# A two-layer hybrid diffusion block: where the 50 last modulation pieces are computed

## The chip, the cores and the metric

The kernel runs on one core of a Trainium2 chip. The metric is the device time of one execution in microseconds (us); several runs are taken and the median counts. An execution has five engines that work side by side: TensorE (PE, matmuls; PEld is its weight load), VectorE (DVE), ScalarE (ACT), GpSimd (POOL) and SyncE (SP, which here issues nearly all loads).

## The reference

Two layers are applied to 256 tokens `x` and 256 context tokens `ctx`, each of width 1024. The part that matters here is the modulation: per layer, `c_act @ w_mod[l] + b_mod[l]` with `w_mod[l]` of 1024 x 6144, for two vectors (`silu(c)` and `silu(c_ctx)`), split in six vectors of 1024.

```
mod = (c_act @ w_mod + b_mod);  sh1, sc1, g1, sh2, sc2, g2 = split(mod, 6)
h = rmsnorm(x) * (1 + sc1) + sh1;  proj = h @ w_in
y = concat(ssd(proj), attention(proj), hyena(proj))
x = x + g1 * (y @ w_out)
x = x + g2 * swiglu(rmsnorm(x) * (1 + sc2) + sh2)
```

The context tokens go through the same layer in layer 0; layer 1 needs of them only what the mixers read. Attention has 8 heads of 64 and 2 key heads; tokens see 512 keys, context tokens 256. The result is `rmsnorm(x, final_g)`.

## The kernel before, in words

Everything is float32. A weight piece is 512 KB (512 rows x 256 columns). It is loaded by SyncE in a ring of four buffers, rounded by ScalarE to `w_hi` (`round_w`, L959), the rest `w_lo` is made by VectorE (`split_w`, L1223), and TensorE takes three matmuls for each product (`block_of`, L515 to L517). A layer is a fixed order of stages, written out by hand on each engine: input projection with the SSD mixer between its pieces ("in", 30 pieces), attention by heads, Hyena mixer, output projection ("out", 12), first and second part of the feed-forward ("gu0", "down0", "gu1", "down1"). Between the mixers all engines meet at a barrier.

The modulation is cut into 48 chunks of 256 columns. The first eight are computed at the start (L472 and L593, matmuls of the same shapes as those of the others). Each of the 40 others is two pieces of 512 KB in the two buffers of `m_raw`: `mod_rows` (L481) multiplies a piece in four groups of 32 columns of the array, eight matmul records for a piece, and frees its buffer (`m_used`); after both, ScalarE copies the row out of PSUM (`copy_row`, L952), and `turn_row` (L491, four records) turns it into per-partition columns. VectorE adds the bias (`read_mod`, L1239) and makes the factors of the norm (`scale_mod`, L1245). Pieces 0 to 29 run in the input projection of layer 0, one per weight piece, between its two halves. Pieces 30 to 79 run in the feed-forward part of layer 0: `mods_in_ffn` puts pieces 30 and 31 ahead of its first matmuls, and 32 to 79 each between the two halves of a weight piece, with a turn at every second. The last chunk of layer 0 (its last gate columns) is read in "gu0"; all of layer 1's modulation is read and scaled at the start of layer 1, on VectorE, before its first normalized block (L1210).

Attention by heads: units of one head and 128 query tokens, 32 in layer 0 (16 with 512 keys, 16 with 256) and 16 in layer 1 (512 keys). In iteration i TensorE does the scores of unit i (L770, two records on 64 rows), the transposes of the probabilities of unit i-1 (L776) and probabilities times values of unit i-2 (L787); VectorE takes the row maximum (L1507) and copies the transposes (L1514), ScalarE the exponential (L1103).

SyncE's queue runs in the order in which it is written. Each weight load waits until the piece four before it is used, each modulation piece until the one two before it is used (L373). In layer 0 modulation pieces 28 to 31 stand between the last weights of the input projection and the first of the output projection (L358).

Of the kernel before, what the change touches and what calls it, by code (L numbers as in the profile page):

```python
# [51 lines left out]
RING = 4  # L52
# [33 lines left out]

MODS_FIRST, MODS_IN = 8, 15
PV_BEFORE = (0, 8 * T // P)
# [5 lines left out]


def ffn_slot(part, s):

    return s + (0, 36)[part]


def mod_rows_at(v):


    if v < 2:
        return 2 * MODS_IN + v
    return 2 * MODS_IN - 2 + v if 4 <= v < 52 else None


def mod_turn_at(v):

    if v == 2:
        return MODS_FIRST + MODS_IN
    return MODS_FIRST + MODS_IN + (v - 4) // 2 if 6 <= v <= 52 and v % 2 == 0 else None
# [45 lines left out]
def backbone(nc, x, c, ctx_in, c_ctx, w_mod, b_mod, norm1_g, w_in, ssd_conv_w, ssd_conv_b, ssd_a_log,  # L159
# [3 lines left out]
    with ExitStack() as stack:  # L163
# [189 lines left out]
        def _(sp):  # L353
# [55 lines left out]
            for l in range(DEPTH):  # L409
                for s in range(30):  # L410
                    if s >= RING or l > 0:
                        load_in(l, s)
                    if l == 0 and s >= RING:
                        load_mod(s - RING + 2)
                if l == 0:
                    for pc in range(28, 32):
                        load_mod(pc)
                g = PLAN[l, "out"][0]
                src = w_out[l].rearrange("(k p) n -> p k n", p=P)
                for s in range(12):  # L420
                    k0 = 4 * (s % 3)
                    load_w(g + s, src[:, k0:k0 + 4, (s // 3) * CW:(s // 3 + 1) * CW], 4)
                for part, (c0, n) in enumerate(FFN):
                    g = PLAN[l, f"gu{part}"][0]
                    src = w_gu[l].rearrange("(k p) n -> p k n", p=P)
                    for s in range(4 * n):
                        up, half = gate_up(part, s // 4, s % 4)
                        col = up * DFF + (c0 + s // 4) * CW
                        load_w(g + s, src[:, 4 * half:4 * half + 4, col:col + CW], 4)
                        if l == 0:  # L430
                            v = ffn_slot(part, s) - RING
                            if v >= 0 and mod_rows_at(v + 2) is not None:
                                load_mod(mod_rows_at(v + 2))
                        if l == 0 and part == 0 and s == RING:
                            load_small(1)
                    g = PLAN[l, f"down{part}"][0]
                    src = w_down[l].rearrange("(k p) n -> p k n", p=P)
                    for s in range(12):
                        k0, k1 = DOWN_ROWS[part][s % 3:s % 3 + 2]
                        load_w(g + s, src[:, 2 * c0 + k0:2 * c0 + k1, (s // 3) * CW:(s // 3 + 1) * CW], k1 - k0)  # L440
                        if l == 0:
                            v = ffn_slot(part, 4 * n + s) - RING
                            if mod_rows_at(v + 2) is not None:
                                load_mod(mod_rows_at(v + 2))
# [15 lines left out]
        def _(pe):  # L460
# [32 lines left out]

            def mods_in_ffn(v):

                if mod_turn_at(v) is not None:
                    turn_row(mod_turn_at(v))
                if v == 4:
                    p.after("mods_read")
                if mod_rows_at(v) is not None:  # L500
                    mod_rows(mod_rows_at(v))
# [65 lines left out]
            for l in range(DEPTH):  # L567
# [196 lines left out]
                for i in range(len(units) + 2):  # L764
                    if i < len(units):
                        t, u = units[i]
                        j, b = u % 2, u // 2
                        k0, keys = (0, T) if t < 2 else (L, L)
                        row = slice(64 * j, 64 * j + 64)
                        p.sig(mm(ps[:, i % 2, 0:keys], qT[row, b, t * P:(t + 1) * P], kT[row, k0:k0 + keys],  # L770
                                 start=True, stop=True), "scores")
                    if 1 <= i <= len(units):
                        t, u = units[i - 1]
                        p.after("probs_ready")
                        for kk in range(4 if t < 2 else 2):
                            last = transpose(ps[:, 2 + (i - 1) % 2, kk * P:(kk + 1) * P], prob[:, (i - 1) % 2, kk * P:(kk + 1) * P], ident)  # L776
                        p.sig(last, "probT_psum")
                    if i >= 2:
# [10 lines left out]
                        p.sig(last, "pv_done")  # L789
                p.after("o_ready", min(tiles, 2))  # L790
# [9 lines left out]
                for s in range(n // L):  # L800
# [3 lines left out]
                    p.sig(last, "spec_psum")  # L804
                    p.after("yspec_ready")
# [6 lines left out]
                for k in range(4):  # L812
                    p.after("hy_sq")
                    p.sig(mm(ps[:, STAT, 0:n], ones, hsq[:, 0:n], start=(k == 0), stop=(k == 3)), "hy_summed")
                p.barrier()
# [16 lines left out]
                for part, (c0, cnt) in enumerate(FFN):  # L832
                    g0, q0 = PLAN[l, f"gu{part}"]
                    if part == 0:
                        if l == 0:
                            mods_in_ffn(0)
                            mods_in_ffn(1)
                        h_pair(g0, q0, n)
                        if l == 0:
                            mods_in_ffn(2)  # L840
                            mods_in_ffn(3)
                    for f in range(1 - part, cnt):
                        for r in range(4):
# [6 lines left out]
                            if l == 0:  # L850
                                mods_in_ffn(ffn_slot(part, 4 * f + r))
                            block_of(i, q, 1, 4, n, h_blocks(half), half == 0, half == 1).then_inc(w_used, 1)
                    g0, q0 = PLAN[l, f"down{part}"]
                    for ch in range(4):
                        for sub in range(3):
# [7 lines left out]
                            for j in range(2):  # L863
                                last = block_of(i, q0 + ch, j, k1 - k0, n, lambda k: (f_hi[:, k0 + k, :], f_lo[:, k0 + k, :]),
                                                sub == 0, sub == 2)
                                if l == 0 and j == 0:
                                    mods_in_ffn(ffn_slot(part, 4 * cnt + 3 * ch + sub))
# [17 lines left out]
        def _(act):  # L885
# [79 lines left out]
            for l in range(DEPTH):  # L965
# [128 lines left out]
                for i in range(8 * tiles):  # L1094
# [19 lines left out]
                p.after("yhy_part", n // L)  # L1114
                for k in range(4):
# [33 lines left out]
                for part, (c0, cnt) in enumerate(FFN):  # L1149
# [6 lines left out]
                    for f in range(cnt):  # L1156
                        for r in range(4):
                            v = ffn_slot(part, 4 * f + r)
                            if l == 0 and mod_turn_at(v) is not None:
                                copy_row(mod_turn_at(v))  # L1160
# [9 lines left out]
                    for s in range(12):  # L1170
                        v = ffn_slot(part, 4 * cnt + s)
                        if l == 0 and mod_turn_at(v) is not None:
                            copy_row(mod_turn_at(v))
# [12 lines left out]
        def _(dve):  # L1186
# [90 lines left out]
            for l in range(DEPTH):  # L1277
# [258 lines left out]
                p.barrier()  # L1536

# [29 lines left out]

                g0, q0 = PLAN[l, "out"]
# [22 lines left out]
                for part, (c0, cnt) in enumerate(FFN):  # L1591
# [6 lines left out]
                    for f in range(cnt):  # L1598
                        for r in range(4):
# [6 lines left out]
                            if l == 0 and (part, f, r) == (0, 0, 3):  # L1606
                                dve.wait_ge(S["row_turned"], MODS_IN + 1)
                                read_mod(0, MODB - 2, MODB)
                                p.sig(V.memset(sm[:, 2, 15:16], 0.0), "mods_read")
# [46 lines left out]
```

## Time and profile before

| | us |
|---|---|
| median of 3 runs | 1698.27 (1693.53 to 1701.72) |
| the profiled execution: its time | 1693.52 |
| its span, first to last instruction | 1691.7 |
| TensorE busy | 1484.2 (88%) |
| VectorE busy | 689.3 (41%) |
| ScalarE busy | 529.0 (31%) |
| mean granted TensorE clock | 0.864 of full speed |

The page shows the span in 40 slices of 42.3 us. In layer 0 the input projection lies in slices 2 to 8, attention in 8 (its last part) to 11, Hyena in 12 and 13, output projection in 14 and 15, the feed-forward part in 15 to 25. A line of the order in time has start, duration, engine, line, operation, tiles and count; a count over 1 merges instructions that follow one another. In brackets stands the idle time of the engine before it, and what ended it.

### The profile page before, as it was taken

The numbers are of one execution on the slowest core, as the hardware profiler recorded it, in microseconds if no ns is written. First come the engines' busy times: TensorE is split into PE (matmuls) and PEld (weight loads), VectorE is DVE, ScalarE is ACT, GpSimd is POOL, SyncE is SP. The second block draws the span as 40 slices with busy tenths as digits, with TensorE's granted clock in tenths as the row PEclk, the third lists the DMA queues.
The fourth block names the chain that finished last, engine by engine and source line by source line (L and its number), as shares of the span: only waits on it lengthen the run. The fifth ranks groups of instructions, "written<-read, shape, count | busy, mean of one in ns | idle before, by whom it ended". The sixth has DMA issues, their size and how long they took to land.

```text
span 1691.7 us, 18898 instructions
## 1 busy us (share of the span) xinstructions
PE 1484.2 (88%) x8044; PEld 1165.1 (69%) x8044; DVE 689.3 (41%) x1048; ACT 529.0 (31%) x848; POOL 1.7 (0%) x8
## 2 busy tenths in 40 slices
PE   5799999939976598999999999779984975899997
PEld 3378887725654386777777778449873653899996
DVE  1532345563333324322222233364575323465554
ACT  4233422421130224322212222225442122444342
POOL 0000000000000000000000000000000000000000
PEclk8699999965557699999999999889996556999998
DMA  9235334320000031645455432204341000455552
GB/s 312 85 100 150 100 100 118 117 65 1 1 0 1 0 94 56 191 155 174 159 165 166 159 121 93 59 14 112 98 115 38 0 1 0 150 161 181 182 178 97
DMA packets 171472, 171.97 MB, mean 102 GB/s; under 512 B 9424, under 2 KB 169850, under 8 KB 171388
## 3 DMA queue, kind: packets, MB, share of 16 engines
q1 hardware_dynamic: 169556, 170.41, 32.5%
q8 instruction: 63, 1.03, 0.3%
q10 hardware_dynamic: 1832, 0.36, 0.1%
q14 instruction: 21, 0.17, 0.0%
HBM read 169.69 MB, written 1.05 MB: 101 GB/s over the span
## 4 chain that ended last, share of the span: by engine, by line
PE 81%; DVE 7%; ACT 4%; DMA 3%; SPq 2%; issue 1%; DVEq 0%; ACTq 0%
PE ps L515 16%; PE ps L517 15%; PE ps L516 15%; PE ps L770 5%; PE ps L787 4%; PE ps L481 3%; PE ps L776 3%; PE ps L808 2%; PE ps L747 2%; PE ps L748 1%; PE ps L749 1%; PE ps L803 1%; PE ps L606 1%; PE ps L640 1%; SPq L366 1%
## 5 line engine op out<-in xcount | busy, mean ns | idle before, releaser
L1223 DVE TENSOR_TENSOR w_lo<-w_raw,w_hi 128x1024 fp32r<-128x1024 f32 (+1 forms) x220 | 263.9, 1204 | 376.1 <-ACT w_hi L959 375.6
L515 PE MATMUL ps<-h_hi,w_hi 128*128 128x512 f32 (+1 forms) x960 | 339.9, 354 | 1.0 <-ACT gate L1168 1.0
L959 ACT ACTIVATE w_hi<-w_raw 128x1024 fp32r<-128x1024 f32 (+1 forms) x220 | 228.0, 1042 | 346.3 <-DMA w_raw<-in_w_gu_dram 131.5
L517 PE MATMUL ps<-h_hi,w_lo 128*128 128x512 f32 (+1 forms) x960 | 330.0, 344 | 0.0
L516 PE MATMUL ps<-h_lo,w_hi 128*128 128x512 f32 (+1 forms) x960 | 329.8, 344 | 0.0
L515 PEld LDWEIGHTS ps<-h_hi,w_hi 128*128 128x128 f32 x960 | 183.7, 191 | 43.8 <-issue 24.9
L515 PE MATMUL ps<-f_hi,w_hi 128*128 128x512 f32 (+1 forms) x544 | 189.3, 348 | 13.8 <-DVEq L322 13.8
L517 PEld LDWEIGHTS ps<-h_hi,w_lo 128*128 128x128 f32 x960 | 183.5, 191 | 22.0
L516 PEld LDWEIGHTS ps<-h_lo,w_hi 128*128 128x128 f32 x960 | 183.9, 192 | 19.0
L517 PE MATMUL ps<-f_hi,w_lo 128*128 128x512 f32 (+1 forms) x544 | 185.0, 340 | 0.0
L516 PE MATMUL ps<-f_lo,w_hi 128*128 128x512 f32 (+1 forms) x480 | 163.4, 340 | 0.0
L515 PEld LDWEIGHTS ps<-f_hi,w_hi 128*128 128x128 f32 x544 | 105.1, 193 | 32.3 <-issue 21.9
L517 PEld LDWEIGHTS ps<-f_hi,w_lo 128*128 128x128 f32 x544 | 104.9, 193 | 11.2
L516 PEld LDWEIGHTS ps<-f_lo,w_hi 128*128 128x128 f32 x480 | 92.9, 194 | 10.2 <-issue 1.0
L770 PE MATMUL ps<-kT,qT 64*128 64x512 f32 (+1 forms) x96 | 81.7, 996 | 1.2 <-ACT kT L1093 1.2
L747 PE MATMUL ps<-w_hi,h_hi 128*128 128x256 f32 x256 | 76.1, 297 | 0.0
L1103 ACT ACTIVATE prob<-ps,sm 128x512 f32<-128x512 f32 (+1 forms) x48 | 29.6, 616 | 147.2 <-DVE sm L1507 147.2
L787 PEld LDWEIGHTS ps<-v_nat,probT 128*128 128x128 f32 x320 | 74.0, 334 | 0.0
L787 PE MATMUL ps<-v_nat,probT 128*128 128x64 f32 x320 | 72.9, 406 | 0.0
L748 PE MATMUL ps<-w_lo,h_hi 128*128 128x256 f32 x256 | 72.9, 285 | 0.0
L749 PE MATMUL ps<-w_hi,h_lo 128*128 128x256 f32 x256 | 72.9, 285 | 0.0
L1507 DVE TENSOR_REDUCE sm<-ps 128x1 f32<-128x512 f32 (+1 forms) x48 | 28.7, 602 | 104.2 <-PE ps L770 104.2
(252 smaller groups left out, 1683.3 us busy)
## 6 DMA issues: line engine op xcount, KB each, us to landing
w_raw<-in_w_gu_dram SPq DMA_DIRECT2D x88, 512.0 KB, 3.6
m_raw<-in_w_mod_dram SPq DMA_DIRECT2D x80, 512.0 KB, 4.9
w_raw<-in_w_in_dram SPq DMA_DIRECT2D x60, 512.0 KB, 4.1
w_raw<-in_w_down_dram SPq DMA_DIRECT2D x32, 512.0 KB, 3.5
w_raw<-in_w_out_dram SPq DMA_DIRECT2D x24, 512.0 KB, 3.5
m_first<-in_w_mod_dram SPq DMA_DIRECT2D x8, 1024.0 KB, 11.8
w_raw<-in_w_down_dram SPq DMA_DIRECT2D x16, 384.0 KB, 3.1
x_nat<-in_x_dram SPq DMA_DIRECT2D x1, 1024.0 KB, 5.3
```

What stands on the lines that cost most here:

```text
L481: last = mm(ps[32 * j:32 * j + 32, MOD, CW:2 * CW], cact[:, 4 * half + j, :], m_raw[:, half, j * CW:(j + 1) * CW], start=(half == 0), stop ...
L515: mm(o, w_hi[:, i % RING, w], hi[:, 0:n], start=first and k == 0, stop=False)
L516: mm(o, w_hi[:, i % RING, w], lo[:, 0:n], start=False, stop=False)
L517: last = mm(o, w_lo[:, i % RING, w], hi[:, 0:n], start=False, stop=final and k == nk - 1)
L747: mm(o, h_hi[:, b, tok], w_hi[:, (i + half) % RING, w], start=(b == 0), stop=False)
L748: mm(o, h_hi[:, b, tok], w_lo[:, (i + half) % RING, w], start=False, stop=False)
L749: last = mm(o, h_lo[:, b, tok], w_hi[:, (i + half) % RING, w], start=False, stop=(b == KD - 1))
L770: p.sig(mm(ps[:, i % 2, 0:keys], qT[row, b, t * P:(t + 1) * P], kT[row, k0:k0 + keys], start=True, stop=True), "scores")
L776: last = transpose(ps[:, 2 + (i - 1) % 2, kk * P:(kk + 1) * P], prob[:, (i - 1) % 2, kk * P:(kk + 1) * P], ident)
L787: last = mm(o, probT[:, i % 2, kk * P:(kk + 1) * P], v_nat[:, v0 + kk, j * HD:(j + 1) * HD], start=(kk == 0), stop=(kk == nk - 1))
L959: A(w_hi[:, i % RING, w], w_raw[:, i % RING, w], ACT.Copy).then_inc(w_hi_done, 1)
L1223: TT(w_lo[:, i % RING, w], w_raw[:, i % RING, w], w_hi[:, i % RING, w].bitcast(F32), ALU.subtract).then_inc(w_lo_done, 1)
```

## The change

Pieces 30 to 79 are computed elsewhere. Pieces 30 to 61 (16 chunks) go one by one into the 32 attention units of layer 0, each behind the unit's scores, with a turn at every second unit; pieces 62 and 63 (one chunk) go into layer 0's Hyena mixer, behind each sequence's spectra; pieces 64 to 79 (8 chunks) go into the 16 attention units of layer 1. ScalarE copies the row after the exponential of every second unit, and in the Hyena mixer before the first square. SyncE loads pieces 28 and 29 behind the first two output weights, and 30 to 63 (layer 1: 64 to 79) in one block behind the fourth. VectorE reads the last of layer 0 and the first 32 blocks of layer 1 at the start of layer 0's output projection, the rest of layer 1 at the start of its Hyena mixer, and tells TensorE in each layer before the heads that it has read what stands in the PSUM bank.

```
+PIECES_ATT = (2 * MODS_IN, 2 * MODS_IN + 34)
+PIECES_HY = 2 * MODS_IN + 32
 # SyncE
-                if l == 0:
-                    for pc in range(28, 32):
-                        load_mod(pc)
 ...
                 for s in range(12):
+                    if s == RING:
+                        for pc in range(PIECES_ATT[l], PIECES_ATT[l] + (34, 16)[l]):
+                            load_mod(pc)
                     k0 = 4 * (s % 3)
                     load_w(g + s, src[:, k0:k0 + 4, (s // 3) * CW:(s // 3 + 1) * CW], 4)
+                    if l == 0 and s < 2:
+                        load_mod(28 + s)
 ...
 # TensorE, attention unit i, behind its scores
+                        pc = PIECES_ATT[l] + i
+                        if i % 2 == 0 and i >= 2:
+                            turn_row(MODS_FIRST + pc // 2 - 1)
+                        if i == 0:
+                            p.after("mods_read")
+                        mod_rows(pc)
 ...
+                turn_row(MODS_FIRST + (PIECES_ATT[l] + len(units)) // 2 - 1)
 ...
 # TensorE, Hyena, behind the spectra of sequence s, and at its end
+                    if l == 0:
+                        mod_rows(PIECES_HY + s)
 ...
+                if l == 0:
+                    turn_row(MODS_FIRST + PIECES_HY // 2)
 ...
 # TensorE, feed-forward (here of a gate or up piece)
                             block_of(i, q, 0, 4, n, h_blocks(half), half == 0, half == 1)
-                            if l == 0:
-                                mods_in_ffn(ffn_slot(part, 4 * f + r))
                             block_of(i, q, 1, 4, n, h_blocks(half), half == 0, half == 1).then_inc(w_used, 1)
 ...
 # ScalarE, attention unit i, behind its exponential; Hyena before the squares
+                    if i % 2 == 1:
+                        copy_row(MODS_FIRST + (PIECES_ATT[l] + i) // 2)
 ...
+                if l == 0:
+                    copy_row(MODS_FIRST + PIECES_HY // 2)
 ...
 # VectorE, start of layer 1
-                    read_mod(1, 0, MODB)
-                    scale_mod(1, 0)
-                    scale_mod(1, 1)
 ...
 # VectorE, before the heads; before Hyena; before the output projection
+                p.sig(V.memset(sm[:, 2, 15:16], 0.0), "mods_read")
 ...
+                if l == 1:
+                    read_mod(1, 2 * KD * 2, MODB)
+                    scale_mod(1, 1)
 ...
+                if l == 0:
+                    read_mod(0, MODB - 2, MODB)
+                    read_mod(1, 0, 2 * KD * 2)
+                    scale_mod(1, 0)
```

## Rows read from the trace of the kernel before

**Rows 1.** Page: 40 slices of 42.3 us, TensorE's busy and granted clock in tenths.

```profile
PE   5799999939976598999999999779984975899997
PEclk8699999965557699999999999889996556999998
```

**Rows 2.** Stretches: length, busy us and records by engine, granted clock, DMA share, GB/s.

```profile
381.56:451.44 69.88, 68.22 (x205) 43.61 (x205) 22.31 (x34) 12.36 (x32) 0.00 (x0) 0.50 0.00 0
451.44:494.00 42.56, 42.56 (x141) 30.38 (x141) 15.76 (x38) 9.05 (x32) 0.00 (x0) 0.50 0.00 0
692.38:999.90 307.52, 307.52 (x1633) 234.34 (x1632) 87.26 (x84) 78.75 (x91) 0.00 (x0) 1.00 0.51 164
...
34.60:40.00 5.40, 5.33 (x52) 2.52 (x56) 0.91 (x5) 0.92 (x3) 0.00 (x0) 0.50 1.05 377
40.50:43.50 3.00, 3.00 (x60) 1.45 (x48) 0.00 (x0) 1.19 (x2) 0.00 (x0) 1.00 1.10 349
52.90:60.10 7.20, 7.16 (x9) 2.44 (x8) 4.62 (x11) 1.81 (x4) 0.00 (x0) 0.50 0.02 6
```

**Rows 3.** Order in time, attention of layer 0: first transposes, a long unit, a short one.

```profile
385.29 1.12 PE L776 MATMUL ps<-c_sq,prob 128*128 128x128 f32 x4 [1.66 <-ACT prob L1103]
...
404.94 2.07 PE L770 MATMUL ps<-kT,qT 64*128 64x512 f32 x2
...
407.85 1.81 PE L787 MATMUL ps<-v_nat,probT 128*128 128x64 f32 x8
...
409.59 2.07 PE L770 MATMUL ps<-kT,qT 64*128 64x512 f32 x2
...
466.15 1.22 PE L770 MATMUL ps<-kT,qT 64*128 64x256 f32 x2
...
468.66 1.22 PE L770 MATMUL ps<-kT,qT 64*128 64x256 f32 x2
```

**Rows 4.** Order in time, feed-forward part of layer 0, between weight matmuls.

```profile
704.77 0.50 PE L491 MATMUL ps<-msel,m_row 128*128 128x2 f32 x4
705.20 0.64 PE L481 MATMUL ps<-m_raw,cact 128*32 128x256 f32 x8
...
717.59 0.50 PE L491 MATMUL ps<-msel,m_row 128*128 128x2 f32 x4
```

**Rows 5.** The same, behind the last piece: first and last of 15 weight matmuls.

```profile
1002.62 0.39 PE L517 MATMUL ps<-h_hi,w_lo 128*128 128x512 f32 x1
...
1005.80 0.39 PE L516 MATMUL ps<-h_lo,w_hi 128*128 128x512 f32 x1
```

**Rows 6.** Order in time, end of layer 0's input projection (SPq: loads issued).

```profile
328.52 0.64 PE L481 MATMUL ps<-m_raw,cact 128*32 128x256 f32 x8
...
342.45 2.88 SPq L358 DMA_DIRECT2D w_raw<-in_w_out_dram  x4
...
344.54 0.39 PE L517 MATMUL ps<-h_hi,w_lo 128*128 128x512 f32 x1
...
347.58 1.06 ACT L959 ACTIVATE w_hi<-w_raw 128x1024 fp32r<-128x1024 f32 x1 [13.99 <-DMA w_raw<-in_w_out_dram]
...
350.43 1.44 ACT L1018 ACTIVATE x<-ps,vecT 128x512 f32<-128x512 f32 x2
```

**Rows 7.** Order in time, start of layer 1 on VectorE.

```profile
1086.69 0.31 DVE L1239 TENSOR_TENSOR modv<-ps,vecT 128x48 f32<-128x48 f32 x2
...
1087.59 1.80 DVE L1210 SCALAR_TENSOR_TENSOR hf<-xT,amod,rstd 128x256 f32<-128x256 f32 x4
```

**Rows 8.** The chain that ended last: start, us, what; turns at the start.

```profile
46.45 6.49 PE ps L593 x32
```

**Rows 9.** Page, part 6: loads of modulation pieces, KB and us to landing.

```profile
m_raw<-in_w_mod_dram SPq DMA_DIRECT2D x80, 512.0 KB, 4.9
```

**Rows 10.** Order in time: Hyena after the first spectra; a row copy in the feed-forward part.

```profile
529.84 9.70 PE L808 MATMUL ps<-c_inv,yspec 128*128 128x256 f32 x32 [7.85 <-DVE yspec L1549]
...
699.32 0.39 ACT L952 ACTIVATE m_row<-ps 128x256 f32<-128x256 f32 x1 [4.19 <-PE ps L481]
```

More of the change, by code:

```diff
@@ L93, in gate_up @@
     return ((0, 0), (1, 0), (0, 1), (1, 1))[r] if (part, f) == (0, 0) else (r // 2, r % 2)
[L96 to L113, printed above, removed]
 def state_at(s):
@@ L429, in _ @@
                         load_w(g + s, src[:, 4 * half:4 * half + 4, col:col + CW], 4)
-                        if l == 0:
-                            v = ffn_slot(part, s) - RING
-                            if v >= 0 and mod_rows_at(v + 2) is not None:
-                                load_mod(mod_rows_at(v + 2))
                         if l == 0 and part == 0 and s == RING:
@@ L440, in _ @@
                         load_w(g + s, src[:, 2 * c0 + k0:2 * c0 + k1, (s // 3) * CW:(s // 3 + 1) * CW], k1 - k0)
[L441 to L444, printed above, removed]
             sp.wait_ge(S["y_nat_ready"], 1)
@@ L492, in turn_row @@
                 p.sig(last, "row_turned")
[L494 to L501, printed above, removed]
             def pair_open(q):
@@ L834, in _ @@
                     if part == 0:
-                        if l == 0:
-                            mods_in_ffn(0)
-                            mods_in_ffn(1)
                         h_pair(g0, q0, n)
-                        if l == 0:
-                            mods_in_ffn(2)
-                            mods_in_ffn(3)
                     for f in range(1 - part, cnt):
@@ L849, in _ @@
                             block_of(i, q, 0, 4, n, h_blocks(half), half == 0, half == 1)
-                            if l == 0:
-                                mods_in_ffn(ffn_slot(part, 4 * f + r))
                             block_of(i, q, 1, 4, n, h_blocks(half), half == 0, half == 1).then_inc(w_used, 1)
@@ L865, in _ @@
                                                 sub == 0, sub == 2)
-                                if l == 0 and j == 0:
-                                    mods_in_ffn(ffn_slot(part, 4 * cnt + 3 * ch + sub))
                             last.then_inc(w_used, 1)
@@ L1157, in _ @@
                         for r in range(4):
-                            v = ffn_slot(part, 4 * f + r)
-                            if l == 0 and mod_turn_at(v) is not None:
-                                copy_row(mod_turn_at(v))
                             if (part, f) != (0, 0) or r >= 2:
@@ L1170, in _ @@
                     for s in range(12):
-                        v = ffn_slot(part, 4 * cnt + s)
-                        if l == 0 and mod_turn_at(v) is not None:
-                            copy_row(mod_turn_at(v))
                         if part == 1 and s % 3 == 0 and s > 0:
@@ L1605, in _ @@
                                 hidden_low(f - 1)
[L1606 to L1609, printed above, removed]
                     g0, q0 = PLAN[l, f"down{part}"]
```

## The prediction, made before the changed kernel ran

> **What bounds the kernel now.** I read the page first, the slices of TensorE and of its clock. TensorE's row stands at 9 both in the feed-forward part and in the attention's first two slices, but the clock row beneath it drops from 9 to 5 in slices 9 to 11 [rows 1]. So both places between which the work moves are full of TensorE work, at different clocks. The stretches by window say it exactly: the attention units of layer 0 (381.56 to 494.00 us) hold TensorE for 68.22 of 69.88 us and 42.56 of 42.56 us (layer 1's 16 units look like the first of these), all at a granted clock of 0.50, which is 1.2 GHz; the feed-forward stretch from the first to the last moved piece (692.38 to 999.90) holds it for 307.52 of 307.52 us at 1.00, which is 2.4 GHz [rows 2]. The order in time inside a unit shows no hole: a unit with 512 keys is two score records, four transposes and eight P·V records, 409.59 - 404.94 = 4.65 us from score to score, and the next scores start where the last P·V record has streamed; a unit with 256 keys is 2.51 us [rows 3]. A busy TensorE here can have modelled ends, so I rely on the starts, and they follow one another.
>
> **What leaves the feed-forward part.** Two rows of a chunk and one turn lie between 48 weight matmuls: from turn to turn 717.59 - 704.77 = 12.82 us [rows 4]. Undisturbed, the matmuls start (1005.80 - 1002.62) / 14 = 0.227 us apart [rows 5], 48 of them 10.90. A chunk thus costs 1.92 us of the path. The stretch holds 24 chunks (384 records of piece matmuls in it, eight to a piece, by the same view): 46.1 us. The whole stretch agrees: 1152 matmuls x 0.227 = 261.5 of 307.52. The 25th chunk's two pieces ran in the idle time before the first feed-forward matmul, and its turn ahead of a weight that was late; they save nothing. The copies of ScalarE there cost nothing, and TensorE is the only engine that becomes free. Nothing is late next: with the pieces out, a weight piece has 24 x 0.227 = 5.45 us, against 1.06 us of rounding [rows 6], about as much of splitting, and one 512 KB load.
>
> **What leaves the end of the input projection.** SP's queue is in order. It loads modulation pieces 28 to 31 before the first output weights; pieces 30 and 31 wait for a buffer, the last until the projection's last piece matmuls are done, so the output weights are issued from 342.45 on. ScalarE has the rounding of the first two of them ahead of the last convolution: it stood idle 13.99 us until 347.58, and began the convolution at 350.43, though TensorE's last projection matmul started at 344.54 [rows 6]. In the changed order the output weight goes first, and waits only for a weight buffer that is free before the piece matmuls at 328.52, 14 us sooner; the two pieces behind it have their buffers by then, the rest come after. Next to be late is that last matmul itself: the convolution starts at about 344.9. That brings forward everything from there to the attention: 5.5 us.
>
> **What leaves the start of layer 1.** VectorE reads and scales all of layer 1's modulation from 1086.69 to 1087.59, in front of the first normalized block [rows 7]: 0.9 us. In its new places (start of the output projection, start of layer 1's Hyena) TensorE has at least its two first weight pieces or its transposes meanwhile; without that cover it would be the same 0.9 us. Removed together: 46.1 + 5.5 + 0.9 = 52.5 us.
>
> **What the attention pays.** Each unit gets one piece (eight records, 32 columns each), every second one a turn (four records), on the engine that has no hole. The start of the kernel has both shapes alone: 52 piece records in 5.33 us busy at 0.50, 0.82 for eight, against 60 in 3.00, 0.40 for eight, at 1.00 [rows 2]; and 32 turn records in 6.49 us, 0.81 for four [rows 8], about twice the 705.20 - 704.77 = 0.43 at full clock [rows 4], so I read them as low clock. Lower bound of a pair of units: 2 x 0.82 + 0.81 = 2.45 us, no cost of changing between kinds of matmul. Upper bound: everything doubles, 2 x 1.92 = 3.84. At full clock such changes cost 1.92 - 2 x 0.40 - 0.43 = 0.69 per chunk, for four of them (in and out of two pieces); between scores and transposes one change is there already, so I take about one of their low-clock value, 0.7 us: 3.15 per pair. There are 16 pairs in layer 0 and 8 in layer 1: 24 x 3.15 = 75.6 us. In each layer the first transposes wait 1.66 us for the first softmax [rows 3]; the first pieces fill that: -3.3. Behind each piece on TensorE stand the transposes, for which VectorE and then ScalarE wait; both get more slack, so ScalarE's copies (0.39 us [rows 10]) and its new wait for the piece matmuls cost nothing. Loads of 512 KB land in 4.9 us [rows 9], and each buffer has two units less one piece, over 6 us even for short units.
>
> In the Hyena mixer TensorE waits for VectorE 7.85 us after the spectra, so two pieces are free; but ScalarE's copy now stands between the last product and the first square: +0.4 [rows 10]. Two memsets on VectorE ahead of the heads: +0.1. What is added: 75.6 - 3.3 + 0.5 = 72.8.
>
> **The sum.** -52.5 + 72.8 = +20.3 us on the profiled execution's 1693.5: 1713.8. The median of the runs shown lies 4.8 above that execution; the result is a median too, so I split the doubt and say 1716. With the bounds for a pair, the sum is +3.5 (24 x 2.45) to +36.9 (24 x 3.84).
>
> On the turn the Trainium skill has another price: "TensorE: Matmul & The Clock Gate", section "LDWEIGHTS (loading the stationary operand)", gives a load time by columns alone with no mention of the clock, so that a turn would cost 0.43 at either clock, and the sum would be about +11. The trace differs: four such records take 0.43 us in one place and 0.81 in the other; I go by the rows.
>
> **The rivals.** *The clock rises in the attention.* Matmuls of the pieces' shape raised it once, at the start: back to back for 5.40 us at 0.50, then at 1.00 [rows 2]. Put among the attention's own, they might do it there, and whatever starts at 1.00 seems to keep it, since the feed-forward stretch never falls. Against it: 112 us of unbroken attention work leave it at 0.50, so do 7.20 us of back-to-back matmuls on 64 rows like the scores', and the raising stretch had nothing but pieces, which will be a fifth of the time. The gain: a unit halves and gets half of 1.92: 4.65 / 2 + 0.96 = 3.29, so -1.36 for 32 long units, and 2.51 / 2 + 0.96 = 2.22, so -0.29 for 16 short ones [rows 3, 4]. In all -43.5 - 4.6 - 52.5: about 1598 us. If it rises only halfway, about 1655. This ends on the other side, faster; it decides once the clock stands at 1.00 for a third of the units or so. In the Trainium skill, "TensorE: Matmul & The Clock Gate", section "Why this matters for your kernels", asks for continuous TensorE work to be granted the full clock; taken by itself it would have the attention at 1.00 already, which the row of 0.50 with a busy TensorE contradicts.
>
> *The pieces are hidden.* If TensorE in fact waits in each unit for the softmax (busy ends are modelled), the added records fill holes: 1693.5 - 52.5 + 0.5 is 1641, or 1646 from the median. Against it: 8 P·V records from 407.85 on end their streaming where the scores start, at 409.59 [rows 3], in every long unit alike.
>
> *Little is lost.* A pair near 2.45: 1698 to 1706. *More is lost*, changes between 32-, 64- and 128-row or column shapes at low clock cost all of the doubled price: 1730 to 1735.
>
> **How the numbers follow.** Forecast (pair 2.8 to 3.6) 0.60; little lost 0.13; more lost 0.10; clock rises 0.13; hidden 0.04. What the measurement tells from no change is about 0.5%, 8.5 us. Slower by more: forecast and more lost and some of the little lost, 0.72; within: 0.10; faster: 0.18. The range, 1690 to 1735, leaves out the clock rise and the hiding and takes in both bounds of a pair; the starts of stages meet the clock at another point each time, which is worth some us more.
>
> **What would show it.** In the changed profile: clock 0.50 through both attentions; unit starts 5.4 to 6.7 us apart for 512 keys, 3.9 to 4.5 for 256, no idle time of TensorE in them; in the feed-forward part of layer 0 weight matmuls 0.227 us apart without piece records, the stretch shorter by 46 us; ScalarE's convolution at the end of layer 0's projection within 0.5 us of TensorE's end. The prediction is wrong if the granted clock in the attention is above 0.6, or if units stay near 4.65.

## The result, and the profile after

The changed kernel takes 1711.07 us (median of 6 runs, 1709.50 to 1713.77), the kernel before 1698.79 beside it (1693.53 to 1701.72): a ratio of 1.0075, 95% interval 1.0057 to 1.0092. It is slower by 0.75%: by 12.3 us between the medians and by 1713.77 - 1693.52 = 20.3 us between the two profiled executions.

The page, as in [rows 1] (slices are 42.8 us now):

```profile
PE   5799999949997669899999999699966985999997
PEclk8699999955555879999999999799985556999998
```

The stretch at 5 in the clock's row is longer, five slices in layer 0 and three in layer 1, with TensorE at 9 above the slices that the attention fills. The stretches by window: layer 0's attention in two parts, the feed-forward part without its ends, layer 1's attention, in the columns of [rows 2]:

```profile
379.00:462.00 83.00, 82.98 (x316) 47.25 (x316) 19.83 (x31) 12.81 (x35) 0.00 (x0) 0.50 0.28 89
462.00:541.70 79.70, 78.98 (x358) 50.26 (x357) 19.75 (x46) 14.28 (x46) 0.00 (x0) 0.50 0.38 119
731.90:1000.00 268.10, 267.39 (x1180) 221.12 (x1179) 90.98 (x86) 73.44 (x71) 0.00 (x0) 1.00 0.32 98
1302.70:1399.90 97.20, 97.17 (x382) 58.19 (x382) 23.11 (x35) 14.64 (x40) 0.00 (x0) 0.50 0.25 76
```

TensorE is busy throughout, at 0.50 in both attentions, at 1.00 in the feed-forward part. Order in time in layer 0's attention, TensorE alone, answering to [rows 3]: the start, two units with 512 keys, the starts of units with 256:

```profile
379.02 2.07 PE L738 MATMUL ps<-kT,qT 64*128 64x512 f32 x2 [0.85 <-ACT kT L1062]
381.02 1.08 PE L458 MATMUL ps<-m_raw,cact 128*32 128x256 f32 x8
382.04 2.07 PE L738 MATMUL ps<-kT,qT 64*128 64x512 f32 x2
...
385.05 1.12 PE L750 MATMUL ps<-c_sq,prob 128*128 128x128 f32 x4
...
410.63 2.07 PE L738 MATMUL ps<-kT,qT 64*128 64x512 f32 x2
412.63 1.01 PE L468 MATMUL ps<-msel,m_row 128*128 128x2 f32 x4
413.57 1.08 PE L458 MATMUL ps<-m_raw,cact 128*32 128x256 f32 x8
...
417.24 2.07 PE L738 MATMUL ps<-kT,qT 64*128 64x512 f32 x2
...
422.90 2.07 PE L738 MATMUL ps<-kT,qT 64*128 64x512 f32 x2
...
482.10 1.22 PE L738 MATMUL ps<-kT,qT 64*128 64x256 f32 x2
...
486.57 1.22 PE L738 MATMUL ps<-kT,qT 64*128 64x256 f32 x2
...
490.10 1.22 PE L738 MATMUL ps<-kT,qT 64*128 64x256 f32 x2
```

A unit with turn and piece is 417.24 - 410.63 = 6.61 us, one with a piece alone 5.66, where both were 4.65: a pair pays 2.97 us. By the starts a turn takes 0.94 and a piece 1.02. Of the units with 256 keys one with turn and piece takes 4.47 us and one with a piece alone 3.53, 8.00 a pair where it was 2 x 2.51: 2.98 us, the same price.

The first transposes, which waited 1.66 us, start at 385.05 with no wait in their row, but this is no gain. The kernel before, at the same place:

```profile
381.56 2.08 PE L770 MATMUL ps<-kT,qT 64*128 64x512 f32 x4 [0.85 <-ACT kT L1093]
```

There the scores of the first two units, which lie on different 64 rows, ran together: four records in 2.08 us. With a piece between them they take 2.07 us each. From the first scores to the first transposes it was 385.29 - 381.56 = 3.73 us and is 385.05 - 379.02 = 6.03, which is 2.30 more for two pieces that take 2.03 by themselves. Filling the wait gave 1.66 us, parting the scores cost 1.93. In layer 1 the same two stretches are 3.74 and 6.03.

Order in time at the end of layer 0's input projection, answering to [rows 6], and one record of the Hyena mixer (ScalarE's copy between the last product and the first square):

```profile
347.62 0.39 PE L485 MATMUL ps<-h_hi,w_lo 128*128 128x512 f32 x1
...
348.05 1.45 ACT L987 ACTIVATE x<-ps,vecT 128x512 f32<-128x512 f32 x2 [2.54 <-PE ps L485]
...
610.24 0.38 ACT L921 ACTIVATE m_row<-ps 128x256 f32<-128x256 f32 x1 [51.15 <-DVE yhy L1523]
```

ScalarE's convolution follows TensorE's last projection matmul by 0.43 us; before it was 5.89. In the feed-forward part weight matmuls follow one another without records between them, two equal ones (every third) 1.36 us apart in six steps, 0.227 us a step, as in [rows 5]:

```profile
800.20 0.39 PE L483 MATMUL ps<-h_hi,w_hi 128*128 128x512 f32 x1
...
801.56 0.39 PE L483 MATMUL ps<-h_hi,w_hi 128*128 128x512 f32 x1
```

The two profiled executions by stage, each between the first records of TensorE that bound it (for the end of P·V the start of its last record):

| stage | before | after | difference | predicted |
|---|---|---|---|---|
| start to the first weight matmul | 88.9 | 92.0 | +3.1 | 0 |
| last projection matmul to first scores, layer 0 | 37.0 | 31.4 | -5.6 | -5.5 |
| first scores to the end of P·V, layer 0 | 113.9 | 160.8 | +46.9 | +48.7 |
| feed-forward part, layer 0 | 418.3 | 371.1 | -47.2 | -46.1 |
| start of layer 1 to its scores | 222.9 | 222.3 | -0.6 | -0.9 |
| attention, layer 1 | 73.7 | 96.8 | +23.1 | +23.5 |
| the rest | | | +0.6 | +0.5 |

They add to 20.3. The first line is code that the change leaves alone. Of the 13 profiled executions of this case only that of the kernel before takes 88.9 us there, the others 90.8 to 92.0; in the changed one the loads of the first modulation chunks took 12.5 us to land at the median instead of 11.8, and the last 16 piece records of the start took 1.93 us at 0.50 instead of 1.07 at 1.00.

### The profile page after: what moved, and what is told of

Read it like the earlier page. It is cut to its first block, busy times and chain, and to the rows that moved or that the text cites. A ratio compares the mean times of both kernels' runs of the same rounds, so it can differ in the third digit from the quotient of the medians.

```text
span 1712.0 us, 18903 instructions
## 1 busy us (share of the span) xinstructions
PE 1513.7 (88%) x8044; PEld 1180.5 (69%) x8044; DVE 689.9 (40%) x1051; ACT 528.0 (31%) x848; POOL 1.7 (0%) x8
## 4 chain that ended last, share of the span: by engine, by line
PE 82%; DVE 7%; ACT 4%; DMA 3%; SPq 2%; issue 1%; DVEq 0%; ACTq 0%
PE ps L483 16%; PE ps L484 15%; PE ps L485 15%; PE ps L738 5%; PE ps L458 4%; PE ps L761 4%; PE ps L750 3%; PE ps L785 2%; PE ps L715 2%; PE ps L468 1%; PE ps L778 1%; PE ps L717 1%; PE ps L716 1%; PE ps L574 1%; PE ps L608 1%
## 5 line engine op out<-in xcount | busy, mean ns | idle before, releaser
L483 PE MATMUL ps<-h_hi,w_hi 128*128 128x512 f32 (+1 forms) x960 | 335.3, 349 | 1.1 <-ACT gate L1138 1.1
L738 PE MATMUL ps<-kT,qT 64*128 64x512 f32 (+1 forms) x96 | 85.8, 996 | 1.2 <-ACT kT L1062 1.2
L458 PE MATMUL ps<-m_raw,cact 128*32 128x256 f32 x640 | 72.4, 537 | 1.1 <-DMA m_raw<-in_w_mod_dram 1.1
## 6 DMA issues: line engine op xcount, KB each, us to landing
m_first<-in_w_mod_dram SPq DMA_DIRECT2D x8, 1024.0 KB, 12.5
```

The lines of the kernel that those rows point to most:

```text
L458: last = mm(ps[32 * j:32 * j + 32, MOD, CW:2 * CW], cact[:, 4 * half + j, :], m_raw[:, half, j * CW:(j + 1) * CW], start=(half == 0), stop ...
L483: mm(o, w_hi[:, i % RING, w], hi[:, 0:n], start=first and k == 0, stop=False)
```

## The experiments

The theory: the chunks cost more in the attention because TensorE has no free time there and runs at 0.50. Its rivals: the price lies in changing between kinds of matmul, in the place, in the loads' order, or not in the clock. "Dense matmul" below is one of 128 rows, 128 columns of weights and 512 streamed columns whose result nobody reads; a profile shows it as two records.

### The order of the loads alone

```diff
-                if l == 0:
-                    for pc in range(28, 32):
-                        load_mod(pc)
...
+                    if l == 0 and s == RING:
+                        for pc in (30, 31):
+                            load_mod(pc)
                     k0 = 4 * (s % 3)
                     load_w(g + s, src[:, k0:k0 + 4, (s // 3) * CW:(s // 3 + 1) * CW], 4)
+                    if l == 0 and s < 2:
+                        load_mod(28 + s)
```

> The kernel before with the new order of SyncE's loads alone: the first two output weights go ahead of modulation pieces 28 to 31; no chunk moves. Theory (prediction): the stretch from the end of layer 0's input projection to the first scores shortens by 5.5 us (37.0 to about 31.5), nothing else moves, the time falls by 5.5 us (0.3%), about 1693 against the median 1698.8. Rival, the 5.7 us that this stretch lost in the changed kernel came from something else that changed too (VectorE's later reading of the modulation): the stretch stays at 37 and the time too. Rival, the gain is given back by the pieces, which land later and hold up their turns: the output projection grows by up to 5 us.

Measured: 1693.02 us (12 runs) against 1697.59 (17 runs), a ratio of 0.9979 (0.9964 to 0.9994), 4.6 us by the medians. Order in time of this kernel at the end of the projection:

```profile
345.89 0.39 PE L519 MATMUL ps<-h_hi,w_lo 128*128 128x512 f32 x1
...
346.32 1.44 ACT L1020 ACTIVATE x<-ps,vecT 128x512 f32<-128x512 f32 x2 [2.54 <-PE ps L519]
...
377.29 2.08 PE L772 MATMUL ps<-kT,qT 64*128 64x512 f32 x4 [0.85 <-ACT kT L1095]
```

From the last matmul to the first scores it is 31.4 us, the same as in the changed kernel. So the load order gives this gain by itself, and the chunks' move has no part in it. Its own profiled execution took 1695.06, no less than that of before, since stages with the same code took longer: the start 2.0 us, and the stage before layer 1's scores 3.5. The latter in the kernel before and then in this one:

```profile
1083.00:1306.00 223.00, 175.13 (x1064) 143.82 (x1064) 132.88 (x243) 87.51 (x156) 0.00 (x0) 0.86 0.25 71
```

```profile
1081.00:1307.50 226.50, 178.20 (x1066) 145.89 (x1066) 133.04 (x243) 87.39 (x155) 0.00 (x0) 0.85 0.25 70
```

The code there is the same; 3.5 us lie between the two, 3.1 of them in TensorE's busy time, with the mean clock 0.01 lower. Such differences have the size of the 8 us by which the difference of the two profiled executions (20.3) and that of the medians (12.3) part: the profiled execution of before lies 5.3 us under the median of its runs, that of the changed kernel 2.7 above its own.

### The place of turn and piece

```diff
                                  start=True, stop=True), "scores")
-                        pc = PIECES_ATT[l] + i
-                        if i % 2 == 0 and i >= 2:
-                            turn_row(MODS_FIRST + pc // 2 - 1)
-                        if i == 0:
-                            p.after("mods_read")
-                        mod_rows(pc)
...
                         p.sig(last, "pv_done")
+                    if i < len(units):
+                        pc = PIECES_ATT[l] + i
+                        if i % 2 == 0 and i >= 2:
+                            turn_row(MODS_FIRST + pc // 2 - 1)
+                        if i == 0:
+                            p.after("mods_read")
+                        mod_rows(pc)
```

> The changed kernel with turn and piece behind the P·V matmuls of a unit instead of between its scores and its transposes; clock at 0.50 as there. Theory: the price of a pair (2.97 us, 0.94 a turn and 1.015 a piece by their starts) is the streaming of the records and a small change between kinds of matmul wherever they stand: 6.61 and 5.66 us a unit again, attention of layer 0 160.8, and the profiled time within 3 us of the changed kernel's (1711); the first transposes wait for the softmax again, +1.7 us a layer. Rival: the change of kind costs up to 0.7 us where there was none before, and this place is dearer: a pair of 3.4 or more, attention of layer 0 +7, of layer 1 +3.

One execution: 1714.69 us, beside a kernel before of 1701.74 (median of 7); the changed kernel took 1713.77 at most, beside 1698.79. By these times alone the two places can't be told apart. Order in time, one pair:

```profile
389.18 2.07 PE L738 MATMUL ps<-kT,qT 64*128 64x512 f32 x2
...
393.69 0.96 PE L468 MATMUL ps<-msel,m_row 128*128 128x2 f32 x4
394.58 1.08 PE L458 MATMUL ps<-m_raw,cact 128*32 128x256 f32 x8
...
401.25 2.07 PE L738 MATMUL ps<-kT,qT 64*128 64x512 f32 x2
```

12.07 us for the two units instead of 12.27: a pair pays 2.77. The place is not what costs; behind P·V it is 0.20 us cheaper, and the two attentions are 2.8 and 1.2 us shorter. The wait of 1.7 us that I had expected at the first transposes did not open, since the first piece here too stands between the first two units' scores, which again take 2.0 us each instead of running together, and gives the softmax that time.

### Dense matmuls ahead of the attention: the clock

```diff
+WARM = ((12, 3, 2, 2), (10, 3, 1, 0))
...
                 for t in range(4):
+                    for _ in range(WARM[l][t]):
+                        mm(ps[:, ACC, :], c_fwd[:, 0, 0:P], c_fwd[:, 1, 0:512], start=True, stop=True)
                     p.after("heads_ready")
```

> The changed kernel with 19 (layer 0) and 14 (layer 1) dense matmuls of 128 rows and 512 columns, whose result nobody reads, on TensorE while it idles ahead of the transposes of the heads. Theory: what a chunk costs in the attention (2.97 us a pair) is set by the granted clock of 0.50, not by the kind of work; a dense stretch just ahead raises it and the attention's own work then keeps it. Then both attentions stand at 1.00, a unit of 512 keys falls from 6.13 to about 3.1 us, one of 256 from 4.4 to about 2.3, a pair's added cost to about 1.9 or less; the attentions take about 85 and 50 us in place of 160.8 and 96.8: about 1590 to 1610 against 1711. Rival 1, the clock falls back at the first scores, as whenever the attention runs: the same time as the changed kernel, or up to 5 us more where the dummies are not hidden. Rival 2, the clock rises but VectorE and ScalarE set the pace (0.69 + 0.69 and 0.69 + 0.19 + 0.2 us a unit, plus the hand-overs between them): units of about 4.5 us, about 1665. Rival 3, the clock holds in part of the attention: in between, and the clock's row shows where.

> The kernel before with the same dense matmuls ahead of the heads. Theory: its attention too goes to 1.00: units of 512 keys from 4.65 to 2.3 to 2.9 us, of 256 keys from 2.5 to 1.3 to 1.6; its 113.9 and 73.7 us of attention shrink by about 50 and 30: about 1620 against 1698.8. Without the pieces' matmuls TensorE waits more on VectorE and ScalarE here. Rival, the clock falls back once units have holes in them: half the gain or less, with the clock row at 5 behind the first units. Rival, never raised: 1698 to 1703.

> The kernel before with both: the new order of SyncE's loads and the dense matmuls. Theory: the sum of the two alone, 5.5 us less than with the dense matmuls only, about 1614. Against the changed kernel with the dense matmuls this tells what moving the chunks alone is worth at the full clock: in the feed-forward part they cost 1.92 us each, in the attention then half of 2.97, 1.5, or less where TensorE would otherwise wait for the softmax: moving them gains (1.92 - 1.5) x 24 = 10 us or up to 46. Rival: at full clock a chunk costs the same 1.92 in the attention, and moving them changes nothing (under 3 us).

With the chunks in the attention: 1614.46, 1614.90, 1653.31 and 1662.95 us in four runs, against 1697.59; all far below both kernels (ratio 0.951, 0.9474 to 0.9545, of the two fastest). The mean granted clock was 0.920 in the first two and 0.894 and 0.900 in the others; the execution with a trace is one of the first two. Its clock's row and order in time: a pair, and the place where the clock fell in layer 0.

```profile
PEclk8699999989956879999999999789997988999998
```

```profile
388.69 1.12 PE L741 MATMUL ps<-kT,qT 64*128 64x512 f32 x2
...
391.74 1.12 PE L741 MATMUL ps<-kT,qT 64*128 64x512 f32 x2
392.79 0.61 PE L469 MATMUL ps<-msel,m_row 128*128 128x2 f32 x4
393.32 0.64 PE L459 MATMUL ps<-m_raw,cact 128*32 128x256 f32 x8
...
395.32 1.12 PE L741 MATMUL ps<-kT,qT 64*128 64x512 f32 x2
...
445.69 0.64 PE L459 MATMUL ps<-m_raw,cact 128*32 128x256 f32 x8 [0.95 <-DMA m_raw<-in_w_mod_dram]
...
448.50 0.64 PE L459 MATMUL ps<-m_raw,cact 128*32 128x256 f32 x8 [0.25 <-DMA m_raw<-in_w_mod_dram]
...
450.78 0.92 PE L459 MATMUL ps<-m_raw,cact 128*32 128x256 f32 x8 [0.25 <-DMA m_raw<-in_w_mod_dram]
```

The same records in the same order take 3.05 + 3.58 = 6.63 us a pair of units instead of 12.27. The softmax chain of ScalarE and VectorE keeps up with that; rival 2 is out. A unit of 256 keys now is faster than the loads of its pieces, TensorE waits three times, and behind the third wait the piece takes 0.92 instead of 0.64: the clock is at 0.50 again and stays there to the end of that attention. In layer 1, whose units all have 512 keys, it held.

The kernel before with the same dense matmuls: 1693.91, 1697.35, 1697.39 and once 1651.59 us (mean clock 0.874 to 0.881, once 0.905). With the load order too: 1694.65 once (0.880), the other four 1639.64 to 1645.47 (0.906 to 0.910; ratio 0.9671, 0.9641 to 0.9700). Only the first run of each has a trace, so where the clock held in the five shorter ones is not shown. Order in time of the former's first units:

```profile
386.36 1.13 PE L773 MATMUL ps<-kT,qT 64*128 64x512 f32 x4 [0.85 <-ACT kT L1096]
389.15 0.66 PE L779 MATMUL ps<-c_sq,prob 128*128 128x128 f32 x4 [1.66 <-ACT prob L1106]
389.74 1.23 PE L773 MATMUL ps<-kT,qT 64*128 64x512 f32 x2
...
391.81 1.80 PE L790 MATMUL ps<-v_nat,probT 128*128 128x64 f32 x8
```

It too was raised (its first four score records take 1.13 us, in the kernel before 2.08) and fell at once, behind waits of 0.85 and 1.66 us; the P·V records are back at 1.80. The changed kernel had the same dense stretch and the same wait of 0.85 us, but pieces where this one waits 1.66 us, and it held. Were the waits to blame, or do the attention's own matmuls not suffice to hold the clock? The sums that I had expected of these two kernels did not come. The Trainium skill ("TensorE: Matmul & The Clock Gate", section "HAM oscillation — how this bites in real kernels") tells of a kernel whose clock falls in waits for loads and that starts each stretch slow; the waits here that were followed by a fall are of 0.25 to 1.66 us.

### Dense matmuls in the waits too

```diff
+WARM = ((14, 2, 1, 1), (12, 2, 0, 0))
...
+                    dense()
                     p.after("qkT_ready")
...
+                        for _ in range(2 if i == 1 else 0):
+                            dense()
                         p.after("probs_ready")
```

The last part is in the kernel of this heading that keeps the chunks in the feed-forward part; of the two others, both changed kernels, the second has `dense(256)`, 256 streamed columns, ahead of each piece of a 256-key unit.

> The kernel before (chunks in the feed-forward part) with a closer dense stretch ahead of the attention (14, 2, 1, 1 and 12, 2, 0, 0 dense matmuls ahead of the four groups of head transposes, one more behind each group) and two dense matmuls in the hole of 1.66 us ahead of the first softmax's transposes. In the kernel before with the first warm-up the clock was raised (1.00 at 372 us) and fell 18 us later, behind holes of 0.85 and 1.66 us; in the changed kernel with it, whose pieces fill the second hole, it held for 70 us. Theory 1, the holes did it: here the clock holds through both attentions, units of 512 keys take 2.3 to 2.5 us, the attentions about 58 and 38 us for 113.9 and 73.7: about 1610. Theory 2, the attention's own matmuls alone are not enough to keep it, the pieces among them are: the clock falls again within the first units, 1650 to 1698.

> The changed kernel with the closer dense stretch (no hole ahead of the first scores but the reach of 0.37 us in layer 1). Of the first version two of four runs took 1615 us and two 1653 and 1663, so the rise was not sure. Theory: the holes of 2.5, 0.86, 0.86 and 0.86 us among the first dense matmuls made it unsure; here all runs lie near 1610 to 1618, both attentions at 1.00 up to the 256-key units of layer 0, where waits for the pieces' loads (0.95 and 0.25 us) let it fall. Rival: whether the clock stays depends on where its steps fall on the chip's own time; the runs spread over 1612 to 1665 as before.

> The same with one dense matmul of 128 x 256 (estimated 0.5 us from 0.46 a record of the 512-column ones) ahead of each piece in layer 0's 256-key units. Theory: at 1.00 these units (2.2 us each) are faster than the loads of the pieces (4.6 us to landing, two buffers); TensorE waits for them, and these waits let the clock fall to 0.50 at 451 us. With 2.7 us a unit the loads keep up, the clock holds, 15 units at 2.7 instead of 4.45 us: about 20 to 25 us less than without them, about 1590. Rival, the fall had another cause (the smaller matmuls of these units): it falls again, and the added matmuls cost 8 to 15 us: about 1625.

The kernel before with its waits filled: 1611.18 us (4 runs, 1610.39 to 1613.44; 0.9491, 0.9452 to 0.9530). Stretch and order in time, layer 0's attention:

```profile
386.00:430.00 44.00, 44.00 (x256) 30.28 (x256) 24.95 (x46) 14.30 (x40) 0.00 (x0) 1.00 0.00 1
```

```profile
390.04 1.12 PE L778 MATMUL ps<-kT,qT 64*128 64x512 f32 x2
...
392.52 1.12 PE L778 MATMUL ps<-kT,qT 64*128 64x512 f32 x2
```

Without any piece the attention holds 1.00; a unit is 2.48 us, against 4.65. So the attention's own matmuls suffice to hold the clock, and theory 2 is out. That the waits did it, theory 1, is what is left, but not shown one by one: this kernel has a closer and longer dense stretch and both waits filled at once, and no run fills a single one. Nor did every wait bring the clock down: with the first dense stretch and the chunks in the attention, waits of 0.86, 0.86 and 0.85 us ahead of the first scores passed at 1.00, and so did one of 0.99 us among the head transposes here. With 2.48 a unit, the pair of the changed kernel pays 6.63 - 4.96 = 1.67 us at full clock, against 2.97 at half.

The changed kernel with no waits ahead of its scores: 1614.67 us, all four runs within 1613.97 to 1616.93 (0.9508, 0.9462 to 0.9554); the spread did not come up in them. Its head transposes wait once, for 1.00 us, at full clock; it still waits once for a load in the 256-key units, and there the clock falls:

```profile
370.79 0.66 PE L735 MATMUL ps<-c_sq,qkn 128*128 128x128 f32 x4 [1.00 <-DVE qkn L1468]
...
441.81 1.08 PE L459 MATMUL ps<-m_raw,cact 128*32 128x256 f32 x8 [0.83 <-DMA m_raw<-in_w_mod_dram]
```

With the short dense matmuls it neither waits nor falls, 1604.24 us (1602.12 to 1607.32; 0.9449, 0.9408 to 0.9490). They fill the wait and add dense work to each unit; which of the two holds the clock is not told apart. The two stretches, first without and then with them:

```profile
444.00:493.00 49.00, 43.04 (x196) 27.11 (x195) 10.82 (x27) 13.03 (x36) 0.00 (x0) 0.50 0.39 118
```

```profile
432.00:477.00 45.00, 45.00 (x329) 27.31 (x329) 15.42 (x39) 12.13 (x40) 0.00 (x0) 1.00 0.60 181
```

The gain is 10.4 us, half of the 20 to 25 expected: the units take 2.81 us each, and the clock had held for the first of them without help. In the layer-0 attention 1.00 holds throughout now, 181 GB/s of loads beside it.

### What the move is worth at full clock, and the fastest version

One kernel with everything that gained and the chunks in the feed-forward part, one changed kernel with dense matmuls and the turn and piece behind P·V, and one with more of them:

```diff
+                for _ in range((8, 6)[l]):
+                    dense()
                 p.after("o_normed")
```

> The kernel before, chunks in the feed-forward part, with the new order of SyncE's loads, the closer dense stretch and the filled hole: everything that gained, without the move of the chunks. Theory: 1611.2 (without the order) less the 4.6 us that the order alone gave: 1606.5 us. Against 1604.2 of the changed kernel with dense matmuls, moving the chunks is worth 0 to 5 us once the attention runs at 1.00: a pair costs 6.63 - 4.96 = 1.67 us there against 1.92 a chunk in the feed-forward part (24 x 0.25 = 6 us), less the dense matmuls that its short units need. Rival: at 1.00 the move itself gains more, since holes of units without pieces are filled; then this kernel stays above 1612.

> The changed kernel with dense matmuls as in the best version so far (1604.2), and turn and piece behind P·V instead of before the transposes. At 0.50 this place took 12.07 us for two units against 12.27. Theory: some 0.1 us less per pair at 1.00 too, 24 pairs: 1601 to 1604. Rival: two pieces no longer stand ahead of the first transposes in the same way, a hole opens there, and the clock falls in some runs: 1604 to 1650.

> The best version so far (1604.2) with 8 and 6 dense matmuls in TensorE's wait of 8.8 and 6.5 us behind the last P·V, ahead of the transposes of the attention's output. Theory: the clock fell in these waits and the transposes (3.65 us for 16), those of the Hyena mixer (3.65) and part of the spectra (10.1 against 7.1 us in layer 1) ran at 0.50; kept at 1.00 they take half: 3.6 us less in layer 0, about 4 in layer 1: about 1597. Rival: the time to fill is at the end on the path (the dense matmuls run late) or the clock falls in the next waits anyway: 1602 to 1606.

Chunks in the feed-forward part: 1608.91 us (5 runs, 1603.03 to 1611.87; 0.9472, 0.9446 to 0.9498). Chunks in the attention behind P·V: 1601.06 us (4 runs, 1599.60 to 1602.13; 0.9428, 0.9404 to 0.9451), the fastest version, some 6% below the two kernels compared. Between the two, on the same chip, lie 7.9 us: at full clock the move is a gain. Some of it is the place behind P·V; the version with turn and piece ahead of the transposes (1604.70 below, same chip) lies 4.2 under the feed-forward one, within the 0 to 5 expected. The two profiled executions are 11.5 us apart. In them the attentions are 42.2 us longer with the chunks, and the stretch from the output projection to layer 1's scores is 47.1 shorter: 4.9 us for the move, beside the 24 x (1.92 - 1.67) = 6 us worked out without the short dense matmuls. The other 6.5 us lie in stages whose code is nearly the same.

The dense matmuls behind the last P·V gave nothing: 1604.70 us (0.9446, 0.9422 to 0.9470) against 1604.24 (0.9449). Order in time, first without them, then with them:

```profile
487.26 3.65 PE L528 MATMUL ps<-c_sq,onat 128*128 128x128 f32 x16 [8.79 <-DVE onat L1508]
492.67 3.65 PE L782 MATMUL ps<-c_sq,hyv 128*128 128x128 f32 x16 [1.75 <-DVEq L306]
497.00 7.13 PE L788 MATMUL ps<-vn,c_fwd 128*128 128x512 f32 x16 [0.69 <-ACT vn L1094]
```

```profile
487.91 1.91 PE L528 MATMUL ps<-c_sq,onat 128*128 128x128 f32 x16
492.25 2.82 PE L784 MATMUL ps<-c_sq,hyv 128*128 128x128 f32 x16 [2.43 <-DVEq L306]
495.76 9.20 PE L790 MATMUL ps<-vn,c_fwd 128*128 128x512 f32 x16 [0.69 <-ACT vn L1096]
```

The transposes took half, as meant, but the clock fell in the waits that follow and the spectra took 9.20 instead of 7.13 us: given back one stage later.

## Why the prediction was right, step by step

- **Forecast and sum.** 1713.8 us for the profiled execution, 1713.77 measured; as a median I said 1716, and 1711.07 came, inside the range. I had split the doubt upward because the profiled execution of before was the fastest of its six; that of the changed kernel was the slowest of its own. The agreement to the tenth is chance: 3.1 us at the start, which I did not have, stand against terms that came out 3 us too dear.
- **What leaves the feed-forward part**: -46.1, measured -47.2. Shown by the matmuls 0.227 us apart with nothing between.
- **End of the projection**: -5.5, measured -5.6, in the changed kernel and with the load order alone.
- **Start of layer 1**: -0.9, measured -0.6 in a stage that varies by 3.5 us without a change; not told apart.
- **What the attention pays**: 3.15 a pair, measured 2.97. The streaming of the records was 2.45 as bounded, the change between kinds 0.52 and behind P·V 0.32, not 0.7. This is the term that was mis-sized, by 24 x 0.18 = 4.3 us. The -3.3 for the filled first waits was wrong in its mechanism: the waits went, but the first two units' scores no longer run together, which cost 2 x 1.93 = 3.9 us, more than was gained. It was hidden by the cheaper pairs, and by the last turn of each layer (2 x 0.94 = 1.9 us), which falls into a wait behind the last P·V: 71.3 - 3.3 + 3.9 - 1.9 = 70.0 us, as the two attentions show, against 72.2 forecast.
- **Hyena copy**: it stands where it was expected, 0.38 us.
- **The signs**: clock, 512-key units and feed-forward part as named. Units of 256 keys were to start 3.9 to 4.5 us apart; those with a turn do (4.47), those without take 3.53, 4.00 on the mean.
- **The rival of a rising clock**: rightly refused for this change, since pieces among the attention's matmuls do not raise it. But the remark that whatever starts at 1.00 seems to keep it was the useful part. With the clock raised beforehand a unit with its share of a pair takes 3.3 us, the 3.29 worked out there, and the time came to 1601 to 1614, near that rival's 1598.
- **The price of a turn in the Trainium skill** ("TensorE: Matmul & The Clock Gate", section "LDWEIGHTS (loading the stationary operand)"), the same at either clock: the four turn records take 0.94 us at 0.50 and 393.32 - 392.79 = 0.53 at 1.00 in the same place. The trace differs from what this section gives; the rows were the right source.
- **Pieces hidden**: out. At 0.50 the units lengthened by all that was put in.

What stays open: what decides whether a wait of under 2 us lets the clock fall; waits of 0.85 to 1.00 us passed at 1.00 in some places, and one of 0.83 us saw the fall in another. With the first dense stretches the same kernel lay at 1614 in two runs and at 1653 and 1663 in two, and only one execution, of the first two, has a trace.

## What to carry to other kernels

Before work is moved to where an engine looks as full as elsewhere, compare the clock of the two places: here a chunk costs 1.92 us in the feed-forward part, 2.97 in an attention at 0.50 and 1.67 in one at 1.00. A long stretch with a busy TensorE at 0.50 was itself the larger gain here: dense matmuls in idle time ahead of it and in its first waits took about 90 us off (0.9491 without moving anything). Try that first, then decide where the work goes, and look behind each faster stretch for the load that is late next.

## What the runs showed of the hardware that was not expected

- The clock can stay at 0.50 through 160 us of TensorE work without a hole, and the same records run through at 1.00 when it was raised ahead of them: the 16 units of 512 keys in layer 0 at 0.50 in the changed kernel, at 1.00 in the last versions. Busy time in the profile does not tell which. No attention that began at 0.50 rose in these profiles, and a start at 1.00 is not enough: with the first dense stretch the kernel before started at 1.00 and was back at 0.50 within its first units.
- Units of 64-row scores, transposes and P·V speed up from 4.65 to 2.48 us (1.88 times) with the clock, a pair's added records from 2.97 to 1.67 (1.78 times).
- Falls to 0.50 came with short waits in four kernels: 0.85 and 1.66 us in two of them, 0.95 with twice 0.25, and one of 0.83 us; the clock did not come back in the attention's own work. Waits of 0.86, 0.86, 0.85 and 1.00 us among dense matmuls and head transposes were not followed by a fall. A wait is thus a suspect and not by itself the cause.
- Two matmuls of 64 rows on different halves of the rows run together when nothing stands between them: the first two units' scores, four records, take 2.08 us, and 2.07 for each two once a piece parts them.
